# Three products per eighth instead of four in the experts' gate/up stage of a decoder step

## The chip, the cores and the metric

One Trainium2 chip, one core of it. The metric is the device time of one execution in microseconds (us), from launch to the last output. The kernel before takes 2096.15 us, the median of 3 runs.

## The reference

One step of a one-layer hybrid decoder for 512 prompt tokens and 8 sample tokens, all in float32: three token mixers (stick-breaking attention, gated DeltaNet, cross-attention), their merge, an output projection with a norm, then a mixture of experts with a second norm. The change lies in the experts. Each of the 520 tokens goes to 8 of 64 experts, and an expert computes for its rows:

```python
D_MODEL, N_EXPERTS, TOP_K, D_EXPERT = 1024, 64, 8, 256

def expert_block(args):
    tok, e = args
    xb = x_pad[tok]
    h = jax.nn.silu(xb @ w_exp_gate[e]) * (xb @ w_exp_up[e])
    return h @ w_exp_down[e]
```

## The kernel before

The program is a row of phases with a barrier between them; `phase_moe` is the one that matters here. It takes the 64 experts one after the other, each with room for `CAP` = 96 token rows, and has a path for overflow rows that is entered only if an expert has more. Loops are unrolled by `NW` = 4 experts, whose weights lie in four buffer pairs `WG` (gate and up, 2 MB) and `WD` (down, 1 MB); the token buffers `xt` and the result banks go in two sets.

For one expert, in the order of the work:

- SP requests the weights of expert n+4 as soon as expert n's gate/up products are done (`expert_gate_up`, L1490), and the down weights when its down product is done (`expert_down`, L1494).
- POOL gathers the 96 rows by indirect DMA (L1795), VectorE transposes them into `xt` (L1971): 128 partitions hold a slice of the 1024 inputs, `KC` = 8 eighths lie behind each other, with 96 token columns in each.
- TensorE runs the gate/up products (`gate_up_products`), 8 eighths accumulating into one bank. The 256 gate columns are cut in two halves, and the up columns too. The first half of each (`gate0`, `up0`) is computed with the tokens stationary (128x96) and 128 weight columns moving, so the result has tokens as rows (L1860). The second half (`gate1`, `up1`) is computed with the weights stationary (128x128) and the 96 token columns moving, so the result is already transposed (L1859; the very last one is L1862). In each eighth the order is gate1, gate0, up1, up0; in the last eighth up0 comes ahead of up1.
- ScalarE takes silu of both gate halves (L1924, L1925), VectorE multiplies by the up halves (L1977, L1978).
- The row half of h is transposed by TensorE (L1866) and copied (L1974); then the down product runs, four products of 512 columns (L1871), and ScalarE copies the rows out (L1928), which POOL scatters (L1800).

TensorE's own order is written by hand: transpose of h for expert u, gate/up of expert u+1, down of expert u. So the activations of expert u+1 run while TensorE does the down product of expert u. In the trace each of these float32 products is two records, each with its own weight load (PEld).

The lines that the prediction also draws on lie elsewhere: L222 (input projection, 260 moving columns), L862 (DeltaNet, 128-wide weights and 64 moving columns) and L1559 (the shared expert in `phase_route`, whose moving operand `wgu[:, :, k, :]` is two runs of 256 floats).

Of the kernel before, what the change touches and what calls it, by code (L numbers as in the profile page):

```python
# [19 lines left out]
P = 128  # L20
D = 1024
KC = D // P
# [28 lines left out]
CAP = 96  # L51
# [1679 lines left out]
def phase_moe(nc, g, x):  # L1731
# [10 lines left out]
    s_gu, s_d, WG, WD = g.s_gu, g.s_d, g.WG, g.WD  # L1742
    s_y = [g.sem(f"moe_y{i}_stored") for i in range(2)]
    with ExitStack() as ctx:
        sb = lambda n, sh: ctx.enter_context(nc.sbuf_tensor("moe_" + n, sh, F32))
        xg, xt = [sb(f"x{i}", [P, XG, DQ]) for i in range(NW)], [sb(f"xt{i}", [P, KC, CAP]) for i in range(2)]
# [10 lines left out]
        gate0, up0 = (lambda b: g.PS[0:CAP, 2 + b, 0:P]), (lambda b: g.PS[0:CAP, 2 + b, P:2 * P])  # L1757
        gate1, up1 = (lambda b: g.PS[:, 2 + b, 2 * P:2 * P + CAP]), (lambda b: g.PS[:, 2 + b, 3 * P:3 * P + CAP])
        BODY = NE // NW - 1

        @block.sync
        def _(sp):

            sp.dma_start(hrow, g.h_dram[0:SEQ, :].rearrange("(t p) d -> p t d", p=P)).then_inc(s["residual_rows"], 16)
            sp.dma_start(hsmp[:, :], g.h_dram[SEQ:T, :]).then_inc(s["residual_rows"], 16)
            with sp.Fori(0, BODY) as i:
                for b in range(NW):
                    sp.wait_ge(s["gu_done"], i * NW + b + 1)
                    expert_gate_up(sp, x, WG[b], bass.ds(i * NW + NW + b, 1), s_gu[b])
                    sp.wait_ge(s["y_done"], i * NW + b + 1)  # L1770
                    expert_down(sp, x, WD[b], bass.ds(i * NW + NW + b, 1), s_d[b])

            total = sp.value_load(g.over[0:1, NE:NE + 1], min_val=0, max_val=NOV)
            sp.wait_ge(s["y_done"], NE)
            sp.sem_inc(s["o_y"], 1)
            with sp.If(total > 0):
                with sp.Fori(0, NOV) as i:
                    with sp.If(total > i):
                        e = sp.value_load(g.over[0:1, bass.ds(i, 1)], min_val=0, max_val=NE - 1)
                        sp.wait_ge(s["o_y"], i + 1)  # L1780
                        expert_gate_up(sp, x, WG[0], bass.ds(e, 1), s["o_w"])
                        expert_down(sp, x, WD[0], bass.ds(e, 1), s["o_w"])
# [68 lines left out]
        @block.tensor  # L1851
        def _(pe):
            def gate_up_products(b, w):

                for k in range(KC):
                    for j, (row_major, col_major) in enumerate(((gate0(b), gate1(b)), (up0(b), up1(b)))):
                        first, last = k == 0 and j == 0, k == KC - 1 and j == 1
                        if not last:
                            nc.tensor.matmul(col_major, WG[w][:, j, k, P:2 * P], xt[b][:, k, :], start=first, stop=False)  # L1859
                        nc.tensor.matmul(row_major, xt[b][:, k, :], WG[w][:, j, k, 0:P], start=False, stop=False)  # L1860
                        if last:
                            ins = nc.tensor.matmul(col_major, WG[w][:, j, k, P:2 * P], xt[b][:, k, :], start=False, stop=True)  # L1862
                return ins

            def h_transpose(b):
                return nc.tensor.transpose(g.PS[:, 4, 0:CAP], hh[b][:, :], g.ident[0:CAP, 0:CAP])  # L1866

            def down_products(b, w):
                for j in (1, 0):
                    for h in range(2):  # L1870
                        ins = nc.tensor.matmul(rows_of(b)[:, h, :], ht[b][:, j, :], WD[w][:, j, h * 512:(h + 1) * 512], start=j == 1, stop=j == 0)  # L1871
                return ins

            def gate_up(i, u):
                pe.wait_ge(s_gu[u % NW], i * 32 + 32 * (u // NW + 1))
                pe.wait_ge(s["xt_copied"], i * NW + u + 1)
                pe.wait_ge(s["h_ready"], i * NW + u + 1)
                gate_up_products(u % 2, u % NW).then_inc(s["gu_done"], 1)

            def h_t(i, u):  # L1880
                pe.wait_ge(s["h_ready"], i * NW + u + 3)
                h_transpose(u % 2).then_inc(s["ht_done"], 1)

            def down(i, u):
                pe.wait_ge(s_d[u % NW], i * 16 + 16 * (u // NW + 1))
                pe.wait_ge(s["ht_copied"], i * NW + u + 1)
                if not isinstance(i, int) or i * NW + u >= 2:
                    pe.wait_ge(s["y_copied"], i * NW + u - 1)
                down_products(u % 2, u % NW).then_inc(s["y_done"], 1)

            gate_up(0, 0)
            for u in range(NW):
                h_t(0, u)
                gate_up(0, u + 1)
                down(0, u)
            with pe.Fori(1, BODY) as i:
                for u in range(NW):
                    h_t(i, u)
                    gate_up(i, u + 1)
                    down(i, u)  # L1900
            for u in range(NW):
                h_t(BODY, u)
                if u + 1 < NW:
                    gate_up(BODY, u + 1)
                down(BODY, u)

            total = pe.value_load(g.over[0:1, NE:NE + 1], min_val=0, max_val=NOV)
            pe.wait_ge(s["y_copied"], NE)
            with pe.If(total > 0):
                with pe.Fori(0, NOV) as i:  # L1910
                    with pe.If(total > i):
                        pe.wait_ge(s["o_xtc"], i + 1)
                        pe.wait_ge(s["o_w"], i * 48 + 48)
                        gate_up_products(0, 0).then_inc(s["o_gu"], 1)
                        pe.wait_ge(s["o_h"], i + 1)
                        h_transpose(0).then_inc(s["o_ht"], 1)
                        pe.wait_ge(s["o_htc"], i + 1)
                        pe.wait_ge(s["o_yc"], i + 1)
                        down_products(0, 0).then_inc(s["o_y"], 1)
# [381 lines left out]
```

## Time and profile before

| | us |
|---|---|
| median of 3 runs (2094.99 to 2102.04) | 2096.15 |
| the profiled execution, its own time | 2099.45 |
| its span, first to last instruction | 2097.7 |
| TensorE busy in it | 1869.2 |
| weight loader busy | 1449.5 |
| VectorE / ScalarE / GpSimd busy | 651.1 / 279.7 / 436.4 |
| L1860, L1859, L1871 matmuls busy | 384.7, 349.3, 230.4 |

The page shows one profiled execution, whose 2099.45 us lie 1.75 above its span. PE is TensorE's matmuls, PEld its weight loads, which overlap them. Matmuls are pipelined and the ends of their records are modelled, so the distance from start to start tells more than a record's length. A row of the order-of-time view merges equal instructions: its start is the first one's start, its length reaches to the last one's end, and xN says how many they are.

### The profile page before, as it was taken

The page shows a single profiled execution, that of the slowest core. Times are in us where ns is not written, and L with a number is a line of the kernel's source. Part 1 is how long each engine was busy: PE and PEld are TensorE (multiplying, and loading weights), DVE is VectorE, ACT ScalarE, POOL GpSimd, SP SyncE. Part 2 cuts the span into 40 slices and gives each one's busy share as a digit, 9 for nine tenths or more (in the row PEclk, how much of TensorE's full clock was granted, in tenths as well). Part 3 has the DMA queues.
Part 4 walks back from the last instruction along what each step waited for, and adds up shares of the span by engine and source line. Part 5 has one row for each costly group of instructions (what it writes and reads, how often), then busy time and mean ns, then how long its engine had stood idle before and what let it go on. Part 6 is the DMA issues. An engine that isn't in the chain of part 4 may idle for free. (4 is left out here: it accounts for less than half of the span.)

```text
span 2097.7 us, 26469 instructions
## 1 busy us (share of the span) xinstructions
PE 1869.2 (89%) x10287; PEld 1449.5 (69%) x10287; DVE 651.1 (31%) x1081; ACT 279.7 (13%) x514; POOL 436.4 (21%) x579
## 2 busy tenths in 40 slices
PE   7999988778779777799899989399999999999968
PEld 6888745447778776596788545177777777777743
DVE  1101034363444443864003333332222222222216
ACT  0000004324211112000100010101111111111111
POOL 1000001100222321000000002664444444444300
PEclk9999997979878877858799988799999999999989
DMA  3222320011000003833332125169999999999927
GB/s 122 80 71 69 102 84 0 0 40 41 0 1 1 0 1 84 263 113 108 103 140 81 60 108 240 51 256 351 361 367 361 366 365 360 358 355 358 356 100 315
DMA packets 104792, 345.84 MB, mean 165 GB/s; under 512 B 18173, under 2 KB 38709, under 8 KB 85524
## 3 DMA queue, kind: packets, MB, share of 16 engines
q1 hardware_dynamic: 84348, 302.36, 39.8%
q0 software_dynamic: 19840, 42.54, 5.6%
q8 instruction: 38, 0.62, 0.1%
q10 hardware_dynamic: 544, 0.13, 0.0%
q14 instruction: 22, 0.18, 0.0%
HBM read 327.23 MB, written 34.07 MB: 172 GB/s over the span
## 5 line engine op out<-in xcount | busy, mean ns | idle before, releaser
L1860 PE MATMUL PS<-w_gu,moe_xt 128*96 128x128 f32 x2048 | 384.7, 275 | 0.0
L1859 PE MATMUL PS<-moe_xt,w_gu 128*128 128x96 f32 x1920 | 349.3, 264 | 13.4 <-DVE moe_xt L1971 13.4
L1859 PEld LDWEIGHTS PS<-moe_xt,w_gu 128*128 128x128 f32 x1920 | 292.3, 193 | 31.5 <-issue 31.5
L1860 PEld LDWEIGHTS PS<-w_gu,moe_xt 128*96 128x96 f32 x2048 | 255.7, 166 | 0.0
L222 PE MATMUL PS<-XT,in_w 128*128 128x260 f32 x1024 | 227.3, 386 | 9.1 <-DMA in_w<-in_w_in 9.1
L1871 PE MATMUL PS<-w_d,moe_ht 128*96 128x512 f32 x512 | 230.4, 593 | 0.4 <-issue 0.4
L222 PEld LDWEIGHTS PS<-XT,in_w 128*128 128x128 f32 x1024 | 196.8, 192 | 39.4 <-issue 9.3
L1795 POOL DMA_INDIRECT moe_x<-scratch_h,moe_gcol x192 | 194.8, 1015 | 97.0 <-POOL moe_gcol L1788 54.5
L1871 PEld LDWEIGHTS PS<-w_d,moe_ht 128*96 128x96 f32 x512 | 78.8, 164 | 102.9 <-issue 102.9
L1977 DVE TENSOR_TENSOR moe_h<-moe_sg,PS 96x128 f32<-96x128 f32 x64 | 18.1, 283 | 349.5 <-ACT moe_sgt L1925 349.5
L1800 POOL DMA_INDIRECT scratch_expert_rows<-moe_y,moe_scol x64 | 60.7, 948 | 288.2 <-DVE moe_xt L1971 163.0
L1971 DVE STREAM_TRANSPOSE moe_xt<-moe_x 128x768 f32<-128x768 f32 x64 | 100.4, 1570 | 6.8 <-DMA moe_x<-scratch_h,moe_gcol 6.8
L1928 ACT ACTIVATE moe_y<-PS 96x1024 f32<-96x1024 f32 x64 | 65.3, 1020 | 196.5 <-PE PS L1871 196.5
L233 DVE COPY PT<-PS 128x520 f32 (+1 forms) x32 | 22.4, 700 | 213.2 <-PE PS L222 213.2
L1359 PE MATMUL PS<-OT,branch_w 128*128 128x260 f32 x384 | 84.4, 383 | 1.4 <-PEq L2176 1.4
L990 POOL TENSOR_TENSOR gdn_MS<-gdn_MT,LM 128x1024 f32<-128x1024 f32 x24 | 59.6, 2483 | 120.6 <-ACT gdn_Y L965 57.6
L484 POOL TENSOR_SCALAR_AFFINE_SELECT sb_sp<-sb_sp 128x128 f32<-128x128 f32 x32 | 9.4, 331 | 352.7 <-DVE sb_sp L468 352.7
L1359 PEld LDWEIGHTS PS<-OT,branch_w 128*128 128x128 f32 x384 | 73.1, 190 | 12.7 <-issue 1.8
L606 PE MATMUL PS<-XT,VT 128*128 128x260 f32 x256 | 67.9, 428 | 14.7 <-ACT PT L617 9.9
L606 PEld LDWEIGHTS PS<-XT,VT 128*128 128x128 f32 x256 | 55.0, 218 | 30.4 <-ACT PT L617 11.7
L1621 POOL MEMSET rt_SC<- 128x64 f32 x1 | 0.2, 151 | 361.0 <-POOLq L2176 361.0
L840 PE MATMUL PS<-gdn_X,gdn_MS 128*128 128x128 f32 x384 | 59.4, 307 | 17.4 <-DVE gdn_X L921 9.7
(405 smaller groups left out, 2374.4 us busy)
## 6 DMA issues: line engine op xcount, KB each, us to landing
w_gu<-in_w_exp_gate SPq DMA_DIRECT2D x64, 1024.0 KB, 9.5
w_gu<-in_w_exp_up SPq DMA_DIRECT2D x64, 1024.0 KB, 12.3
w_d<-in_w_exp_down SPq DMA_DIRECT2D x64, 1024.0 KB, 6.5
in_w<-in_w_in SPq DMA_DIRECT2D x16, 1024.0 KB, 5.7
fin_row<-scratch_expert_rows SPq DMA_DIRECT2D x16, 1024.0 KB, 21.2
PT<-in_cache_sb_k SPq DMA_DIRECT2D x32, 256.0 KB, 5.8
PT<-in_cache_sb_v SPq DMA_DIRECT2D x32, 256.0 KB, 2.9
VT<-in_w_in POOLq DMA_DIRECT2D x4, 1024.0 KB, 7.1
```

Source lines behind the costliest of these rows:

```text
L222: ins = nc.tensor.matmul(g.PS[:, 2 * c + h, 0:TH], W[b][:, k, c * P:(c + 1) * P], g.XT[:, k, h * TH:(h + 1) * TH], start=k == 0, stop=k == ...
L606: ins = self.nc.tensor.matmul(g.PS[:, self.bank + h, 0:TH], g.GW[c // 2 % 2][:, k, (c % 2) * P:(c % 2 + 1) * P], g.XT[:, k, h * TH:(h + 1) ...
L840: ins = nc.tensor.matmul(two(0)[:, h, :], MS[p][:, h, :], X[:, h, :], start=True, stop=True)
L990: pool.tensor_tensor(MS[p][:, :, :], MT[:, :, :], g.LM[:, bass.ds(i * 2 + p + 1, 1), :].to_broadcast([P, H, P]), ALU.mult).then_inc(s["ms_ ...
L1359: ins = nc.tensor.matmul(g.PS[:, 2 * (n % 3) + h, 0:TH], W[br][:, c, j * P:(j + 1) * P], g.OT[:, 4 * br + c, h * TH:(h + 1) * TH], start=c ...
L1795: pool.indirect_dma_start(out=xg[u][:, q, :], out_offset=None, in_=h_quarters, in_offset=bass.IndirectOffsetOnAxis(ap=gcol[u][:, q:q + 1], ...
L1800: pool.indirect_dma_start(out=g.y_dram, out_offset=bass.IndirectOffsetOnAxis(ap=scol[b][0:CAP, :], axis=0), in_=yy[b][:, :], in_offset=Non ...
L1859: nc.tensor.matmul(col_major, WG[w][:, j, k, P:2 * P], xt[b][:, k, :], start=first, stop=False)
L1860: nc.tensor.matmul(row_major, xt[b][:, k, :], WG[w][:, j, k, 0:P], start=False, stop=False)
L1871: ins = nc.tensor.matmul(rows_of(b)[:, h, :], ht[b][:, j, :], WD[w][:, j, h * 512:(h + 1) * 512], start=j == 1, stop=j == 0)
L1928: return nc.scalar.activation(yy[b][:, :].rearrange("p (b n) -> p b n", b=2), rows_of(b), ACT.Copy)
L1971: return nc.vector.transpose(xt[b][:, :, :].rearrange("p k (q j) -> p q k j", j=32), xg[u][:, :, :].rearrange("p q (i k) -> p q k i", k=KC))
```

## The change

In each eighth, the two products with the tokens stationary (gate0 and up0, 128 moving columns each) become one product with 256 moving columns, which lie in two runs of 128 floats of `WG`. The order in an eighth is now gate1, the wide product, up1, in the last eighth as well. Lines from here on move up by three: L1859 becomes L1856 (gate1) and L1859 (up1), L1860 becomes L1857, L1866 becomes L1863, L1871 becomes L1868.

```diff
@@
             def gate_up_products(b, w):
 
                 for k in range(KC):
-                    for j, (row_major, col_major) in enumerate(((gate0(b), gate1(b)), (up0(b), up1(b)))):
-                        first, last = k == 0 and j == 0, k == KC - 1 and j == 1
-                        if not last:
-                            nc.tensor.matmul(col_major, WG[w][:, j, k, P:2 * P], xt[b][:, k, :], start=first, stop=False)
-                        nc.tensor.matmul(row_major, xt[b][:, k, :], WG[w][:, j, k, 0:P], start=False, stop=False)
-                        if last:
-                            ins = nc.tensor.matmul(col_major, WG[w][:, j, k, P:2 * P], xt[b][:, k, :], start=False, stop=True)
+                    nc.tensor.matmul(gate1(b), WG[w][:, 0, k, P:2 * P], xt[b][:, k, :], start=k == 0, stop=False)
+                    nc.tensor.matmul(g.PS[0:CAP, 2 + b, 0:2 * P].rearrange("p (j f) -> p j f", j=2), xt[b][:, k, :],
+                                     WG[w][:, :, k, 0:P], start=False, stop=False)
+                    ins = nc.tensor.matmul(up1(b), WG[w][:, 1, k, P:2 * P], xt[b][:, k, :], start=False, stop=k == KC - 1)
                 return ins
```

TensorE, from the transpose of h into the first eighth of the next expert, before (the size is that of the result: `128x96` is a weight-stationary product, `96x128` a token-stationary one):

```order
L1866 MATMUL PS<-ident,moe_h1 128x96
L1859 MATMUL PS<-moe_xt0,w_gu2 128x96
L1860 MATMUL PS<-w_gu2,moe_xt0 96x128
L1859 MATMUL PS<-moe_xt0,w_gu2 128x96
L1860 MATMUL PS<-w_gu2,moe_xt0 96x128
L1859 MATMUL PS<-moe_xt0,w_gu2 128x96
```

and the same place now, with one row of the second eighth as above:

```order
L1863 MATMUL PS<-ident,moe_h1 128x96
L1856 MATMUL PS<-moe_xt0,w_gu2 128x96
L1857 MATMUL PS<-w_gu2,moe_xt0 96x256
L1859 MATMUL PS<-moe_xt0,w_gu2 128x96
L1856 MATMUL PS<-moe_xt0,w_gu2 128x96
```

Before, the two kinds alternate; now L1859 (up1) and the next L1856 (gate1), both weight-stationary, stand behind each other.

TensorE at the end of an expert's gate/up products, with the down product of the expert before it (four products) and the next transpose, before:

```order
L1859 MATMUL PS<-moe_xt1,w_gu1 128x96
L1860 MATMUL PS<-w_gu1,moe_xt1 96x128 x2
L1862 MATMUL PS<-moe_xt1,w_gu1 128x96
L1871 MATMUL PS<-w_d0,moe_ht0 96x512 x4
L1866 MATMUL PS<-ident,moe_h1 128x96
```

and now:

```order
L1856 MATMUL PS<-moe_xt1,w_gu1 128x96
L1857 MATMUL PS<-w_gu1,moe_xt1 96x256
L1859 MATMUL PS<-moe_xt1,w_gu1 128x96
L1868 MATMUL PS<-w_d0,moe_ht0 96x512 x4
L1863 MATMUL PS<-ident,moe_h1 128x96
```

Here the two token-stationary products already stood behind each other and become one; the down product and the transpose keep their places.

## Rows read from the trace of the kernel before

**Rows 1.** The page, parts 1 and 2: engines' busy time, and TensorE's clock by slices.
```profile
PE 1869.2 (89%) x10287; PEld 1449.5 (69%) x10287; DVE 651.1 (31%) x1081; ACT 279.7 (13%) x514; POOL 436.4 (21%) x579
...
PEclk9999997979878877858799988799999999999989
```

**Rows 2.** Busy by stretch: stretch, length, PE, PEld, DVE, ACT, POOL, granted clock, DMA share, GB/s.
```profile
1364.50:1375.10 10.60, 9.64 (x64) 9.47 (x64) 2.04 (x3) 0.41 (x2) 7.20 (x9) 0.73 0.14 38
1375.10:2019.30 644.20, 644.18 (x4599) 508.99 (x4600) 142.55 (x256) 89.12 (x188) 270.51 (x364) 1.00 0.92 344
```

**Rows 3.** L1866, transpose of h: ns min/median/max, then first and last start.
```profile
L1866 PE MATMUL PS<-ident,moe_h x64: 247/248/308, 1375.1 to 2019.3; 96*128 96x96 f32 x64
```

**Rows 4.** The page, part 5, two groups of the expert stage: busy us, mean ns.
```profile
L1860 PE MATMUL PS<-w_gu,moe_xt 128*96 128x128 f32 x2048 | 384.7, 275 | 0.0
...
L1871 PE MATMUL PS<-w_d,moe_ht 128*96 128x512 f32 x512 | 230.4, 593 | 0.4 <-issue 0.4
```

**Rows 5.** Weight loader in order of time, start of an expert: start, length, instruction.
```profile
1385.41 0.30 PEld L1859 LDWEIGHTS PS<-moe_xt,w_gu 128*128 128x128 f32 x2 [0.29 <-issue]
1385.63 0.25 PEld L1860 LDWEIGHTS PS<-w_gu,moe_xt 128*96 128x96 f32 x2
1385.83 0.30 PEld L1859 LDWEIGHTS PS<-moe_xt,w_gu 128*128 128x128 f32 x2
1386.05 0.25 PEld L1860 LDWEIGHTS PS<-w_gu,moe_xt 128*96 128x96 f32 x2
```

**Rows 6.** Weight loader, end of the same expert's products and its down product.
```profile
1391.06 0.25 PEld L1860 LDWEIGHTS PS<-w_gu,moe_xt 128*96 128x96 f32 x2
1391.25 0.30 PEld L1859 LDWEIGHTS PS<-moe_xt,w_gu 128*128 128x128 f32 x2
1391.48 0.47 PEld L1860 LDWEIGHTS PS<-w_gu,moe_xt 128*96 128x96 f32 x4
1391.89 0.30 PEld L1862 LDWEIGHTS PS<-moe_xt,w_gu 128*128 128x128 f32 x2
1392.11 0.25 PEld L1871 LDWEIGHTS PS<-w_d,moe_ht 128*96 128x96 f32 x2
1392.63 0.16 PEld L1871 LDWEIGHTS PS<-w_d,moe_ht 128*96 128x96 f32 x1 [0.27 <-issue]
1393.06 0.16 PEld L1871 LDWEIGHTS PS<-w_d,moe_ht 128*96 128x96 f32 x1 [0.27 <-issue]
...
1395.20 0.14 PEld L1866 LDWEIGHTS PS<-ident,moe_h 96*128 96x128 f32 x1 [0.27 <-issue]
1395.63 0.30 PEld L1859 LDWEIGHTS PS<-moe_xt,w_gu 128*128 128x128 f32 x2 [0.29 <-issue]
```

**Rows 7.** Weight loader at L862, and that line's load lengths in ns.
```profile
594.28 1.87 PEld L862 LDWEIGHTS PS<-PT,gdn_XT 128*128 128x128 f32 x16
...
L862 PEld LDWEIGHTS PS<-PT,gdn_XT x64: 191/192/193, 594.3 to 810.1; 128*128 128x128 f32 x64
```

**Rows 8.** L222's records in order of time, its group's mean, and L1559's records.
```profile
109.64 10.68 PE L222 MATMUL PS<-XT,in_w 128*128 128x260 f32 x48
...
L222 PE MATMUL PS<-XT,in_w 128*128 128x260 f32 x1024 | 227.3, 386 | 9.1 <-DMA in_w<-in_w_in 9.1
...
1274.50 8.75 PE L1559 MATMUL PS<-rt_wgu,XT 128*128 128x512 f32 x20
```

**Rows 9.** ScalarE and VectorE after an expert's gate/up products.
```profile
1392.39 0.27 ACT L1924 ACTIVATE moe_sg<-PS 96x128 f32<-96x128 f32 x1 [5.77 <-PE PS L1862]
...
1393.04 0.24 DVE L1978 TENSOR_TENSOR moe_ht<-moe_sgt,PS 128x96 f32<-128x96 f32 x1
```

**Rows 10.** Weight loader in the first expert, at the lower clock.
```profile
1364.84 0.44 PEld L1860 LDWEIGHTS PS<-w_gu,moe_xt 128*96 128x96 f32 x2
1365.21 0.55 PEld L1859 LDWEIGHTS PS<-moe_xt,w_gu 128*128 128x128 f32 x2
1365.64 0.44 PEld L1860 LDWEIGHTS PS<-w_gu,moe_xt 128*96 128x96 f32 x2
```

## The prediction

> **What bounds the kernel now.** I began with the page's engine shares and its slices [rows 1]: TensorE is busy 89% of the span, and in the last third, where the experts run, its clock stands at 9, so nearly full. Next came the busy times by stretch [rows 2]: from the first transpose of h (1375.10) to the last (2019.30) PE is busy 644.18 of 644.20 us at a granted clock of 1.00, the 2.4 GHz level, while the weight loader (PEld) is busy 509 us and the 16 DMA engines 0.92. So TensorE sets the pace, and the DMA stands close behind. L1866 runs once per expert, 64 times between those two moments [rows 3], so an expert takes (2019.3 - 1375.1) / 63 = 10.225 us. The reader should see that every tenth of a microsecond in one expert's TensorE stream is paid 64 times, and that the others' work is cover until 0.92 x 10.225 = 9.41 us, where the DMA would take over.
>
> But "PE busy" does not say what TensorE is busy with. In the trace a product is two records, each with its weight load: L1860 has 2048 records, which is 64 experts x 16 products x 2 [rows 4]. The loader's own order of time shows the pace [rows 5]. The two 128-wide loads of a product with the weights stationary (L1859) start 0.22 us before the next product's load; the two 96-wide loads of a product with the tokens stationary (L1860) 0.20 us before theirs. At the end of an expert two L1860 products stand together and their four loads take 0.41 us [rows 6], where a lone pair just ahead takes 0.19: so a 96-wide load lasts 0.110 when 128 columns stream ahead of it, and 0.41 - 3 x 0.110, about 0.085, when 96 columns do. All this fits one rule: **from one load's start to the next is the longer of two things, the load's own time, and the streaming of the record just ahead.** A 128-wide load takes 0.111, a 96-wide one at most 0.085; a stream of 96 columns takes at most 0.085, one of 128 columns 0.110.
>
> A pair by this rule is 0.111 + 0.111 + 0.085 + 0.110 = 0.417 us. An eighth is two pairs, 0.835. In the last eighth the order differs (two L1860 products in a row): 0.222 + 0.085 + 0.110 + 0.110 + 0.110 + 0.222 = 0.859. Seven and one make 7 x 0.835 + 0.859 = 6.704, and the rows show 1392.11 - 1385.41 = 6.70 [rows 5, 6]. The rest, 1395.63 - 1392.11 = 3.52, is the down product and the transpose of h, which the change does not touch.
>
> **The change, part by part.** It takes out 8 products per expert: 16 of 64 records, each with a 96-wide load. It adds 128 columns to each of the 8 products that stay with the tokens stationary. And it moves the two weight-stationary products of neighbouring eighths, up1 and the next gate1, next to each other.
>
> *The wide product.* The expert stage has no record with 256 columns. L222 streams 260: 48 records in 10.68 us, the last 0.386 long, so (10.68 - 0.386) / 47 = 0.219 apart [rows 8], or 0.2156 for 256 columns. Both records together take 0.431, against 4 x 0.110 for what they replace: a gain of about 0.01 per eighth, no more, because the merged columns must still be streamed. Its operand lies in two runs of 128 floats. Bounds: the shared expert's L1559 reads two separate runs of 256 and keeps (8.75 - 0.593) / 19 = 0.429 per 512 columns, taking the last record's length from L1871 [rows 4, 8]; that is the pace of the contiguous 512 in L1871, 0.43 [rows 6]. So the lower end is no cost. The upper end is that each run is paid as a record of its own, 2 x 0.110. I take no cost, since L1559 is the same kind of access.
>
> *The loads.* Sixteen loads of 0.085 vanish, but they were under streams of 0.085 and 0.110; they end last nowhere. In exchange both records of the wide product cover the loads behind them, with over 0.1 us to spare each.
>
> *The new neighbourhood.* Today, the second record of each weight-stationary product (96 columns) has a 96-wide load of the next product under it: 0.085. After the change, up1's second record has gate1's 128-wide load under it. Bounds: 0.085 if that load is somehow early; 0.112 if it goes as the nearest row. That row is L862, 128-wide loads behind each other with only 64 columns streaming: (1.87 - 0.19) / 15 = 0.112 [rows 7]. I take 0.111, as between the two loads of one L1859 product [rows 5].
>
> *The sum.* An eighth becomes gate1 0.111 + 0.111, wide product 0.085 + 0.216, up1 0.216 + 0.111 = 0.850. Eight make 6.804 against 6.704: **+0.10 us per expert**: +0.0155 in each of seven eighths, -0.0085 in the last, where the old order was worse. Sixty-three experts: 6.3 us. The first runs its first 7 pairs at the lower clock (0.73 over the stretch [rows 2]; a pair is 0.80 us [rows 10]): there two 128-wide loads take 0.43 and the 96-wide pair 0.37, so an eighth goes from 1.60 to about 3 x 0.215 + 0.16 + 2 x 0.43 = 1.665, and with the warm remainder this expert loses about 0.25. In all about **+6.5 us**. An error of 1 ns in each of the six terms is 0.05 us per expert at worst; with errors of both signs I give the sum 5 to 8 us.
>
> *What stays at nothing.* The activations start when the last product is done and both gating products follow at 1393.04 [rows 9]; L1866 needs them at 1395.63 [rows 6], over 2 us later, and between them lies the down product, unchanged. This cover ends only if the down product shrinks below about 1.2 us. The weight requests on the SP queue wait for the end of the gate/up products and come 0.1 us later per expert; the DMA has 0.8 us per expert to spare, and the later pace gives it more. Nothing on POOL's queue moves.
>
> One rule of the Trainium skill speaks for another outcome. The row shows a loader that runs just one record ahead: in the down product each of the 96-wide loads comes 0.43 us after the one before, with 0.27 us of idle loader ahead of it [rows 6]. The Trainium skill, page "TensorE: Matmul & The Clock Gate", section "Part 2: What happens when you issue a matmul", says that TensorE's 64-deep reorder window pulls weight loads ahead of matmuls in flight. Read as several loads ahead, that would make streams alone the bound, and the sum would come out as the first rival has it instead of +6.5; by the row it does not.
>
> **The rivals.**
>
> *The loads get ahead (faster).* If the loader used the wide product's long streams to load more than one set in advance, only streams would count: 4 x 0.084 + 2 x 0.216 = 0.768 per eighth, 6.14 per expert, -0.56 x 64 = -36 us, about 2060, near the DMA's 9.41 us per expert. In a lesser form only gate1's first load gets ahead: 0.824 per eighth, 6.60, -0.11 x 64 = -7 us, about 2089. It decides as soon as up1's second record is followed within 0.085. For: the loader will stand idle over 0.1 us twice per eighth. Against: the idle loader under the down product [rows 6], and today's pair, whose loads and streams each sum to 0.39 but which takes 0.417. Chance 0.06.
>
> *The two runs are not one stream (slower still).* At the upper bound the wide record takes 0.220: 16 x 0.004 x 64 = 4 us more, +10.6, about 2107. Against it stands L1559 [rows 8]. Chance 0.06.
>
> *The change does not do what it says.* The built program has 24 products per expert where there were 32, the wide one as one instruction, so I fold what is left of this into the spread.
>
> **How the numbers follow.** A measurement of this kernel can tell about 0.3%, 6.3 us, from no change. The profiled execution took 2099.45 us, 3.3 above the median of 2096.15; the difference carries over to either. From the median, 2096.15 + 6.5 = 2102.7; from the profiled execution 2106. My own sum has the chance 0.88 and lies just beyond the 0.3%: with 5 to 8 us from the terms and runs that spread from 2094.99 to 2102.04, I split it 0.49 slower, 0.39 within. With the rivals: slower 0.55, same 0.39, faster 0.06. The range goes from 2098, the sum's low end of 5 us less 3 for the spread of the median, to 2108.5, which takes in the second rival and its own spread; the faster cases are left out.
>
> **What would show it.** In the profile after, L1866 should come every 10.32 us instead of 10.225, with PE still busy all the time and the DMA share a little below 0.92. In the loader's order of time, gate1's two loads should take 0.22 to the wide product's, those 0.30, and up1's 0.33 to the next gate1's. The loader's busy time should fall by some 30 of its 509 us [rows 2] without any gain: its sixteen loads fewer per expert leave gaps only under the wide products. I am wrong if the load of gate1 follows up1's second load by 0.085 (the loads get ahead), if the wide records stand over 0.22 apart, or if idle time appears on PE, above all ahead of the gate/up products, which would mean a wait that I have not seen.

## The result, and the profile after

The changed kernel takes 2103.82 us, the median of 20 runs (2098.68 to 2109.05), against 2096.76 of 20 runs of the kernel before: 7.1 us more, a ratio of 1.0032 with a 95% interval of 1.0023 to 1.0041. It is slower by 0.3%, about the amount forecast (+6.5) and within the range; the interval puts the rise between 4.8 and 8.6 us.

The page of the changed kernel, engines and TensorE's clock by slices:

```profile
PE 1877.2 (89%) x9263; PEld 1415.9 (67%) x9263; DVE 650.7 (31%) x1081; ACT 279.7 (13%) x514; POOL 436.9 (21%) x579
...
PEclk9999998979878877857799989799999999999989
```

TensorE's busy time rose by 8.0 us against [rows 1], the loader's fell by 33.6 (1449.5 to 1415.9), and the clock is granted as before but for single slices. So there are fewer weight loads, and the kernel takes more time.

Busy times by stretch: first expert, from the first transpose of h to the last, and the rest. Columns: stretch, length, PE, PEld, DVE, ACT, POOL, granted clock, DMA share, GB/s:

```profile
1366.40:1376.77 10.37, 9.35 (x49) 8.13 (x49) 2.02 (x3) 0.41 (x2) 6.85 (x9) 0.77 0.15 41
1376.77:2027.83 651.06, 651.06 (x3592) 476.38 (x3592) 142.15 (x256) 89.12 (x188) 271.12 (x364) 1.00 0.91 340
2027.83:2105.40 77.57, 49.04 (x111) 20.31 (x109) 36.92 (x41) 12.92 (x37) 2.02 (x3) 0.87 0.68 269
```

The middle stretch has grown from 644.20 us [rows 2] to 651.06, by 6.86; PE is busy all of it at the full clock again, the loader 476 us instead of 509, the DMA 0.91 instead of 0.92. So no wait has been added on TensorE; its own work takes longer. The rest of the difference between the two executions lies in the other parts: the experts begin at 1366.40 instead of 1364.50, the first expert takes 10.37 instead of 10.60, and the tail 77.57 instead of 2097.7 - 2019.3 = 78.4. Together, 1.9 + 6.86 - 0.2 - 0.8 = 7.7, which is the difference of the spans, 2105.4 - 2097.7.

The transpose of h, one per expert (ns min/median/max, first and last start):

```profile
L1863 PE MATMUL PS<-ident,moe_h x64: 247/248/303, 1376.8 to 2027.8; 96*128 96x96 f32 x64
```

From the first to the last, the stretch of 651.06 us above, that is 651.06 / 63 = 10.334 us per expert, where it was 10.225 [rows 3]. (The tenths of such a row leave 0.002 us per expert open; by them alone it is 10.333.) The page's groups for the merged product and the untouched down product (busy us, mean ns):

```profile
L1857 PE MATMUL PS<-w_gu,moe_xt 128*96 128x256 f32 x1024 | 307.3, 382 | 0.0
...
L1868 PE MATMUL PS<-w_d,moe_ht 128*96 128x512 f32 x512 | 230.4, 593 | 0.4 <-issue 0.4
```

The down product has kept its 230.4 us [rows 4]; the merged product has 1024 records where L1860 had 2048.

The weight loader in order of time, start of an expert:

```profile
1387.16 0.30 PEld L1856 LDWEIGHTS PS<-moe_xt,w_gu 128*128 128x128 f32 x2 [0.29 <-issue]
1387.39 0.25 PEld L1857 LDWEIGHTS PS<-w_gu,moe_xt 128*96 128x96 f32 x2
1387.69 0.41 PEld L1859 LDWEIGHTS PS<-moe_xt,w_gu 128*128 128x128 f32 x2
1388.02 0.30 PEld L1856 LDWEIGHTS PS<-moe_xt,w_gu 128*128 128x128 f32 x2
```

These answer to [rows 5]. gate1's two loads (L1856) start 0.23 ahead of the merged product's, those 0.30 ahead of up1's, and up1's (L1859) 0.33 ahead of the next gate1's. An eighth is 1388.02 - 1387.16 = 0.86, or over the seven to 1393.12 (the first row below), 0.851. The end of the same expert:

```profile
1393.12 0.30 PEld L1856 LDWEIGHTS PS<-moe_xt,w_gu 128*128 128x128 f32 x2
...
1393.98 0.25 PEld L1868 LDWEIGHTS PS<-w_d,moe_ht 128*96 128x96 f32 x2
...
1397.07 0.14 PEld L1863 LDWEIGHTS PS<-ident,moe_h 96*128 96x128 f32 x1 [0.27 <-issue]
1397.50 0.19 PEld L1856 LDWEIGHTS PS<-moe_xt,w_gu 128*128 128x128 f32 x1 [0.29 <-issue]
```

From 1387.16 to 1393.98 the eight eighths take 6.82 us, where [rows 5, 6] have 6.70; the rest of the expert, 1397.50 - 1393.98, is 3.52 as it was. The cover that I named still holds: the second gating product starts at 1394.91, and the transpose that needs it has its load at 1397.07:

```profile
1394.91 0.24 DVE L1975 TENSOR_TENSOR moe_ht<-moe_sgt,PS 128x96 f32<-128x96 f32 x1
```

### The profile page after: what moved, and what is told of

Read it like the earlier page. It is cut to its first block and busy times, and to the rows that moved or that the text cites. A ratio compares the mean times of both kernels' runs of the same rounds, so it can differ in the third digit from the quotient of the medians.

```text
span 2105.4 us, 24421 instructions
## 1 busy us (share of the span) xinstructions
PE 1877.2 (89%) x9263; PEld 1415.9 (67%) x9263; DVE 650.7 (31%) x1081; ACT 279.7 (13%) x514; POOL 436.9 (21%) x579
## 5 line engine op out<-in xcount | busy, mean ns | idle before, releaser
L1857 PE MATMUL PS<-w_gu,moe_xt 128*96 128x256 f32 x1024 | 307.3, 382 | 0.0
L222 PE MATMUL PS<-XT,in_w 128*128 128x260 f32 x1024 | 226.1, 384 | 9.1 <-DMA in_w<-in_w_in 9.1
L1868 PE MATMUL PS<-w_d,moe_ht 128*96 128x512 f32 x512 | 230.4, 593 | 0.4 <-issue 0.4
L1859 PEld LDWEIGHTS PS<-moe_xt,w_gu 128*128 128x128 f32 x1024 | 195.6, 191 | 40.3
L222 PEld LDWEIGHTS PS<-XT,in_w 128*128 128x128 f32 x1024 | 195.7, 191 | 39.4 <-issue 9.3
L1856 PE MATMUL PS<-moe_xt,w_gu 128*128 128x96 f32 x1024 | 198.8, 276 | 13.3 <-DVE moe_xt L1968 13.3
L1859 PE MATMUL PS<-moe_xt,w_gu 128*128 128x96 f32 x1024 | 183.7, 261 | 0.0
L1856 PEld LDWEIGHTS PS<-moe_xt,w_gu 128*128 128x128 f32 x1024 | 156.3, 193 | 31.5 <-issue 31.5
L1868 PEld LDWEIGHTS PS<-w_d,moe_ht 128*96 128x96 f32 x512 | 78.7, 164 | 103.0 <-issue 103.0
L1857 PEld LDWEIGHTS PS<-w_gu,moe_xt 128*96 128x96 f32 x1024 | 128.7, 166 | 0.0
L606 PE MATMUL PS<-XT,VT 128*128 128x260 f32 x256 | 72.3, 449 | 11.7 <-ACT PT L617 6.6
```

What stands on the lines that cost most here:

```text
L222: ins = nc.tensor.matmul(g.PS[:, 2 * c + h, 0:TH], W[b][:, k, c * P:(c + 1) * P], g.XT[:, k, h * TH:(h + 1) * TH], start=k == 0, stop=k == ...
L606: ins = self.nc.tensor.matmul(g.PS[:, self.bank + h, 0:TH], g.GW[c // 2 % 2][:, k, (c % 2) * P:(c % 2 + 1) * P], g.XT[:, k, h * TH:(h + 1) ...
L1856: nc.tensor.matmul(gate1(b), WG[w][:, 0, k, P:2 * P], xt[b][:, k, :], start=k == 0, stop=False)
L1857: nc.tensor.matmul(g.PS[0:CAP, 2 + b, 0:2 * P].rearrange("p (j f) -> p j f", j=2), xt[b][:, k, :], WG[w][:, :, k, 0:P], start=False, stop= ...
L1859: ins = nc.tensor.matmul(up1(b), WG[w][:, 1, k, P:2 * P], xt[b][:, k, :], start=False, stop=k == KC - 1)
```

## The experiments

Two theories stood against each other. **Neighbourhood**: what costs is that up1 and the next gate1, both with a 128-wide weight load, have become neighbours, while merging as such gives a little back. **Merging**: the wide product itself is slow, through its length, its two runs or its place. The signs for products below: A is weight-stationary (gate1, up1), B token-stationary (gate0, up0), W the merged one. Six of the seven variants were run once. Single runs spread by several microseconds, so they are judged by the distance between transposes of h, which repeats to a few nanoseconds: three of them come to 10.335 us per expert, where the changed kernel has 10.334. In the edits shown, `...` stands for lines left out, the lines taken out among them.

### The neighbours without the merging

Four products per eighth, in the order A B B A, against the kernel before:

```diff
...
+                    nc.tensor.matmul(gate1(b), WG[w][:, 0, k, P:2 * P], xt[b][:, k, :], start=k == 0, stop=False)
+                    nc.tensor.matmul(gate0(b), xt[b][:, k, :], WG[w][:, 0, k, 0:P], start=False, stop=False)
+                    nc.tensor.matmul(up0(b), xt[b][:, k, :], WG[w][:, 1, k, 0:P], start=False, stop=False)
+                    ins = nc.tensor.matmul(up1(b), WG[w][:, 1, k, P:2 * P], xt[b][:, k, :], start=False, stop=k == KC - 1)
```

> Four products per eighth as before, but in the order gate1, gate0, up0, up1 throughout, so up1 and the next gate1 are neighbours without any merged product. Theory (the neighbourhood of two 128-wide loads costs, the merged product gives a little back): seven eighths become 0.859 instead of 0.835, +0.168 us per expert, transpose of h every 10.39 us, +10.8 us in all, about 2107.5 or 1.005 of before; so slower than the merged version. Rival (the merged product is what costs, the order is free): 10.225 us per expert, 1.000 of before.

Measured: 2109.95 us against 2097.69 of before in the same session, a ratio of 1.006 (1.0046 to 1.0073, so 9.6 to 15.3 us more). The transpose of h:

```profile
L1863 PE MATMUL PS<-ident,moe_h x64: 247/248/307, 1371.4 to 2026.3; 96*128 96x96 f32 x64
```

And the loader in order of time, start of an expert:

```profile
1579.36 0.30 PEld L1856 LDWEIGHTS PS<-moe_xt,w_gu 128*128 128x128 f32 x2 [0.29 <-issue]
1579.58 0.25 PEld L1857 LDWEIGHTS PS<-w_gu,moe_xt 128*96 128x96 f32 x2
1579.78 0.27 PEld L1858 LDWEIGHTS PS<-w_gu,moe_xt 128*96 128x96 f32 x2
1580.00 0.30 PEld L1859 LDWEIGHTS PS<-moe_xt,w_gu 128*128 128x128 f32 x2
1580.22 0.30 PEld L1856 LDWEIGHTS PS<-moe_xt,w_gu 128*128 128x128 f32 x2
```

(2026.3 - 1371.4) / 63 = 10.395 us per expert, +0.17 as expected. up1's loads (L1859) start 0.22 before gate1's (L1856), and gate1's 0.22 before gate0's. In the rows the longer time shows at up0 (L1858), whose two loads take 0.22 where a pair of 96-wide loads took 0.20 [rows 5]: by the rule, neither of them lies under a short stream any more, and the short stream of up1's second record now has gate1's 128-wide load under it. Not a column and not a load differs from the kernel before; the order alone costs 10.7 us over 63 experts. Merging then takes back (10.395 - 10.334) x 63 = 3.8 us.

### The merging without the neighbours

The kernel before, with W in the last eighth alone, where a 96-wide load follows up1:

```diff
...
+                    nc.tensor.matmul(gate1(b), WG[w][:, 0, k, P:2 * P], xt[b][:, k, :], start=k == 0, stop=False)
+                    if k < KC - 1:
...
+                    else:
+                        nc.tensor.matmul(g.PS[0:CAP, 2 + b, 0:2 * P].rearrange("p (j f) -> p j f", j=2), xt[b][:, k, :],
+                                         WG[w][:, :, k, 0:P], start=False, stop=False)
+                        ins = nc.tensor.matmul(up1(b), WG[w][:, 1, k, P:2 * P], xt[b][:, k, :], start=False, stop=True)
```

> As before, but gate0 and up0 are merged in the last eighth alone, where up1 is followed by the down product's 96-wide load. Theory: merging without the neighbourhood gains: 4 x 0.110 become 2 x 0.216, -0.009 us per expert, 10.216 instead of 10.225, -0.6 us in all, too little for a timing but visible in the order of time. Rival (merging costs as such): 10.24 us per expert or more.

Measured: 2096.47 us in one run. The transpose of h:

```profile
L1868 PE MATMUL PS<-ident,moe_h x64: 247/248/303, 1372.5 to 2016.3; 96*128 96x96 f32 x64
```

And the loader in the last eighth (L1862 is W):

```profile
1419.32 0.30 PEld L1856 LDWEIGHTS PS<-moe_xt,w_gu 128*128 128x128 f32 x2
1419.54 0.25 PEld L1862 LDWEIGHTS PS<-w_gu,moe_xt 128*96 128x96 f32 x2
1419.84 0.41 PEld L1864 LDWEIGHTS PS<-moe_xt,w_gu 128*128 128x128 f32 x2
1420.17 0.25 PEld L1873 LDWEIGHTS PS<-w_d,moe_ht 128*96 128x96 f32 x2
```

(2016.3 - 1372.5) / 63 = 10.219. The tenths of the row leave 0.002 open, so this lies below 10.225, by about the gain expected, and cannot be 10.24. The last eighth takes 1420.17 - 1419.32 = 0.85, where [rows 6] have 1392.11 - 1391.25 = 0.86. So merging alone costs nothing here, and gains about what the sum of streams says. It is too little to show in the time of a run.

### One run of 256 instead of two of 128

Against the changed kernel:

```diff
-                                     WG[w][:, :, k, 0:P], start=False, stop=False)
+                                     WG[w][:, 0, k, :].rearrange("p (j f) -> p j f", j=2), start=False, stop=False)
```

> As the changed kernel, but the merged product reads one run of 256 floats (all gate columns) instead of two runs of 128, so the first half of the up columns is not computed. Theory (two runs are one stream): nothing changes, 10.333 us per expert, the merged product's loads 0.30 ahead of up1's. Rival (two runs are paid apart): the merged records get up to 4 ns shorter, 10.27 us per expert, 4 us less in all.

Measured: 2102.08 us in one run. The transpose of h:

```profile
L1863 PE MATMUL PS<-ident,moe_h x64: 247/248/303, 1372.1 to 2023.2; 96*128 96x96 f32 x64
```

And the group of W's records (busy us, mean ns):

```profile
L1857 PE MATMUL PS<-w_gu,moe_xt 128*96 128x256 f32 x1024 | 307.2, 382 | 0.0
```

(2023.2 - 1372.1) / 63 = 10.335, and a mean of 382 ns for W's records as in the changed kernel. The loader starts W's loads 0.30 ahead of up1's here too (1579.36 - 1579.06 in one expert). The two runs of 128 floats in W stream as one; the second rival of the prediction is out.

### A narrower load for gate1

Against the changed kernel:

```diff
-                    nc.tensor.matmul(gate1(b), WG[w][:, 0, k, P:2 * P], xt[b][:, k, :], start=k == 0, stop=False)
+                    n = P if k == 0 else CAP
+                    nc.tensor.matmul(gate1(b)[0:n], WG[w][:, 0, k, P:P + n], xt[b][:, k, :], start=k == 0, stop=False)
```

> As the changed kernel, but gate1 loads 96 weight columns instead of 128 in eighths 1 to 7, with the same 96 columns streaming, so 32 of the features of its half get only the first eighth's sum. Theory (the load's width sets the pace there): up1's second record has a load of 0.085 under it instead of 0.111, and gate1's first record too: -0.052 in seven eighths, 9.97 us per expert, -23 us against the changed kernel, about 2080, with the DMA share up to 0.94. Rival (two products of the same kind behind each other cost as such, whatever the load): no more than gate1's own 0.026 goes, 10.15 us per expert.

Measured: 2078.62 us in one run, 19 below the kernel before and 25 below the changed one; it leaves out part of the products, so it is a test and not a faster kernel. The transpose of h:

```profile
L1864 PE MATMUL PS<-ident,moe_h x64: 247/248/303, 1371.7 to 1999.3; 96*128 96x96 f32 x64
```

The loader at the start of an expert (L1857 is gate1, 128 wide in eighth 0 and 96 after):

```profile
1570.99 0.30 PEld L1857 LDWEIGHTS PS<-moe_xt,w_gu 128*128 128x128 f32 x2 [0.29 <-issue]
1571.22 0.25 PEld L1858 LDWEIGHTS PS<-w_gu,moe_xt 128*96 128x96 f32 x2
1571.52 0.41 PEld L1860 LDWEIGHTS PS<-moe_xt,w_gu 128*128 128x128 f32 x2
1571.85 0.25 PEld L1857 LDWEIGHTS PS<-moe_xt,w_gu 128*96 128x96 f32 x2
1572.02 0.25 PEld L1858 LDWEIGHTS PS<-w_gu,moe_xt 128*96 128x96 f32 x2
1572.32 0.41 PEld L1860 LDWEIGHTS PS<-moe_xt,w_gu 128*128 128x128 f32 x2
```

The whole stretch of the experts, with the columns as above:

```profile
1371.70:1999.30 627.60, 627.57 (x3592) 452.89 (x3592) 142.36 (x256) 89.09 (x188) 270.21 (x364) 1.00 0.93 353
```

(1999.3 - 1371.7) / 63 = 9.962 us per expert. With the 96-wide load two gate1 loads take 1572.02 - 1571.85 = 0.17 instead of 0.23. The products are neighbours of the same kind still, and as many columns stream; only the load's width has changed, and with it the rows of gate1's result. The rival would have left 10.15. TensorE stays busy throughout, with the DMA at 0.93 (0.94 at most was expected).

### More columns beside the same load

Against the changed kernel:

```diff
-                    ins = nc.tensor.matmul(up1(b), WG[w][:, 1, k, P:2 * P], xt[b][:, k, :], start=False, stop=k == KC - 1)
+                    m = P if k < KC - 1 else CAP
+                    flat = xt[b][:, :, :].rearrange("p k c -> p (k c)")[:, k * CAP:k * CAP + m]
+                    ins = nc.tensor.matmul(g.PS[:, 2 + b, 3 * P:3 * P + m], WG[w][:, 1, k, P:2 * P], flat, start=False, stop=k == KC - 1)
```

> As the changed kernel, but up1 streams 128 columns instead of 96 in eighths 0 to 6 (32 of the next eighth's token columns ride along into bank columns that nobody reads). Theory (beside a 128-wide load of 0.111, a stream of 96 columns leaves about 0.026 of array time unused in each of up1's records): the extra columns cost nothing, 10.33 to 10.35 us per expert. Rival (streams set the pace and the loads are hidden): two records of 0.026 more in seven eighths, +0.36, 10.70 us per expert, +23 us in all.

Measured: 2101.57 us in one run. The transpose of h:

```profile
L1865 PE MATMUL PS<-ident,moe_h x64: 248/248/304, 1371.4 to 2022.5; 96*128 96x96 f32 x64
```

The loader from W of eighth 0 on (L1861 is up1):

```profile
1578.35 0.25 PEld L1857 LDWEIGHTS PS<-w_gu,moe_xt 128*96 128x96 f32 x2
1578.66 0.41 PEld L1861 LDWEIGHTS PS<-moe_xt,w_gu 128*128 128x128 f32 x2
1578.98 0.30 PEld L1856 LDWEIGHTS PS<-moe_xt,w_gu 128*128 128x128 f32 x2
1579.21 0.25 PEld L1857 LDWEIGHTS PS<-w_gu,moe_xt 128*96 128x96 f32 x2
```

The group of the widened up1:

```profile
L1861 PE MATMUL PS<-moe_xt,w_gu 128*128 128x128 f32 x896 | 172.6, 274 | 0.0
```

(2022.5 - 1371.4) / 63 = 10.335. A third more columns stream in 896 records, and an expert takes as long as in the changed kernel, to the 0.002 that the row leaves open; up1's loads are 0.32 ahead of gate1's, where they were 0.33. The rival by which streams set the pace and loads are hidden would have needed 10.70.

### The neighbours at another place

W first, then gate1, then up1, in eighths 1 to 7, against the changed kernel:

```diff
...
+                    if k == 0:
+                        nc.tensor.matmul(gate1(b), WG[w][:, 0, k, P:2 * P], xt[b][:, k, :], start=k == 0, stop=False)
...
+                    if k > 0:
+                        nc.tensor.matmul(gate1(b), WG[w][:, 0, k, P:2 * P], xt[b][:, k, :], start=k == 0, stop=False)
```

> As the changed kernel, but in eighths 1 to 7 the merged product comes first, then gate1, then up1, so the two weight-stationary products are neighbours inside an eighth and not across its edge. Theory (neighbours of 128-wide loads cost, wherever they stand): 10.333 us per expert as in the changed kernel. Rival (the edge between eighths costs, by another address or buffer): 10.15 to 10.25 us per expert.

Measured: 2108.91 us in one run. The transpose of h:

```profile
L1866 PE MATMUL PS<-ident,moe_h x64: 247/248/306, 1378.7 to 2029.8; 96*128 96x96 f32 x64
```

And the loader in eighth 1 (W is L1858, gate1 L1861, up1 L1862):

```profile
1586.33 0.25 PEld L1858 LDWEIGHTS PS<-w_gu,moe_xt 128*96 128x96 f32 x2
1586.63 0.41 PEld L1861 LDWEIGHTS PS<-moe_xt,w_gu 128*128 128x128 f32 x2
1586.96 0.30 PEld L1862 LDWEIGHTS PS<-moe_xt,w_gu 128*128 128x128 f32 x2
1587.18 0.25 PEld L1858 LDWEIGHTS PS<-w_gu,moe_xt 128*96 128x96 f32 x2
```

(2029.8 - 1378.7) / 63 = 10.335, as in the changed kernel. The 0.30, 0.33, 0.22 are the same three distances in another order; the edge between eighths has no cost of its own. The single run's time is high because the first transpose came at 1378.7, 7 us later than in the variant above (1371.4). That lies ahead of the expert loop, and this execution had the lower clock for longer: 0.902 granted over its span, against 0.909 there. Why it had was not tried.

### Merging in every second eighth

Eighths alternate between A W A and B A B A, against the changed kernel:

```diff
...
+                    if k % 2 == 0:
...
+                    else:
+                        nc.tensor.matmul(gate0(b), xt[b][:, k, :], WG[w][:, 0, k, 0:P], start=False, stop=False)
+                        nc.tensor.matmul(gate1(b), WG[w][:, 0, k, P:2 * P], xt[b][:, k, :], start=k == 0, stop=False)
+                        nc.tensor.matmul(up0(b), xt[b][:, k, :], WG[w][:, 1, k, 0:P], start=False, stop=False)
+                        ins = nc.tensor.matmul(up1(b), WG[w][:, 1, k, P:2 * P], xt[b][:, k, :], start=False, stop=k == KC - 1)
```

> Merged product in the even eighths only (gate1, merged, up1), alternation in the odd ones (gate0, gate1, up0, up1), so 128-wide loads are neighbours at three places of an expert instead of seven. Theory: an even eighth with its neighbour 0.8515, an odd one 0.836, 4 x 1.6875 = 6.75 against 6.704 before and 6.81 in the changed kernel: 10.27 us per expert, +3 us against before. Rival (the merged product costs, at four places of eight): 10.28; the places of the waits in the loader's order of time tell the two apart.

Measured: 2099.03 us in one run. The transpose of h:

```profile
L1869 PE MATMUL PS<-ident,moe_h x64: 247/248/307, 1371.8 to 2018.6; 96*128 96x96 f32 x64
```

And the loader from up1 of eighth 0 (L1860) over gate0 of eighth 1 (L1862) to its up1 (L1865) and the next gate1 (L1857):

```profile
1577.69 0.41 PEld L1860 LDWEIGHTS PS<-moe_xt,w_gu 128*128 128x128 f32 x2
1578.02 0.25 PEld L1862 LDWEIGHTS PS<-w_gu,moe_xt 128*96 128x96 f32 x2
1578.22 0.30 PEld L1863 LDWEIGHTS PS<-moe_xt,w_gu 128*128 128x128 f32 x2
...
1578.63 0.30 PEld L1865 LDWEIGHTS PS<-moe_xt,w_gu 128*128 128x128 f32 x2
1578.86 0.30 PEld L1857 LDWEIGHTS PS<-moe_xt,w_gu 128*128 128x128 f32 x2
```

(2018.6 - 1371.8) / 63 = 10.267, the 10.27 expected. Behind up1 of eighth 0 stands gate0, whose pair of loads takes 0.20 as in the kernel before; behind up1 of eighth 1 stands gate1, and the neighbourhood is back. In this run the two theories lay too near in the total to be told apart; that the sum comes out for a mixed order is what it adds.

## Why the prediction was right

**The bound.** TensorE's stream, paid 64 times, with no wait: as read. In the two traces 63 experts x (10.334 - 10.225) = 6.9 us, and the medians of 20 runs differ by 7.1. That this counts as slower and not as within the noise was a near thing: the prediction put the limit at 0.3%, gave the two 0.55 and 0.39, and the rise is 0.32%, with an interval from 0.23%.

**The new neighbourhood.** The term that decided was up1's second record, with gate1's load of 0.111 under it instead of one of 0.085. The loader's rows show it, and four runs pin it down: the order without the merging costs 10.7 us, a narrower load takes the cost away, more columns beside the same load are free, and the place in the eighth is indifferent.

**The wide product.** Forecast 0.431 for both records; up1's first load comes 0.30 after W's own, as said. The size of the whole was a little low: +0.10 per expert forecast, +0.109 measured, 0.6 us in all, inside the 5 to 8 that the terms allowed. The sum carries half nanoseconds that its terms do not show: eight times 0.850 are 6.800, and the 6.804 is eight times the 0.8505 that lies behind its +0.0155. An eighth came to 0.851, and the eight to 6.82; which of the six terms was short, rows of a hundredth cannot tell.

**The last eighth.** I put its -0.0085 down to an old order that was "worse". The size holds, the reason does not: by the rule, the order A B B A costs only where an A follows, as in the first experiment, and in the last eighth a 96-wide load of the down product follows. What is left is the merged product's own gain at the one place with no such neighbour, as the run with merging in the last eighth alone suggests. No run has the alternation up to the end.

**The first expert.** Forecast about +0.25 at the lower clock. Its eighths there do take what I summed, 1.62 and 1.65 us against 1.665:

```profile
1366.40 0.50 PEld L1856 LDWEIGHTS PS<-moe_xt,w_gu 128*128 128x128 f32 x2 [13.61 <-issue]
...
1368.02 0.55 PEld L1856 LDWEIGHTS PS<-moe_xt,w_gu 128*128 128x128 f32 x2
...
1369.67 0.55 PEld L1856 LDWEIGHTS PS<-moe_xt,w_gu 128*128 128x128 f32 x2
```

But the stretch became shorter, 10.37 us at a granted clock of 0.77, because the full clock came back earlier in this execution: at the granted clocks 0.73 and 0.77, an estimate of the time at the lower level is 2 x 0.27 x 10.60 = 5.7 us before and 2 x 0.23 x 10.37 = 4.8 now. Why it did was not tried. So this small term had the wrong sign in the profiled execution. It is luck that the total came so near to +6.5: the 63 experts took 0.6 us more than forecast and the first 0.5 less.

**The loads that vanish.** Sixteen loads per expert fewer, the loader 33 us less busy (some 30 forecast), and no gain: they had ended last nowhere.

**The rivals.** That loads get ahead: the loader stood idle under W and still began gate1's load only one record ahead, 0.11 after up1's second (up1's two loads take 0.33, of which 0.22 are W's second stream). The sentence of the Trainium skill ("TensorE: Matmul & The Clock Gate", section "Part 2: What happens when you issue a matmul") on loads pulled ahead holds here for one load, and the reading of it as several fails; the trace decides. That two runs are paid apart: refuted by the run with one run of 256. That the order of products is free, the rival of the first experiment: refuted by it.

No version here that computes the whole result is measurably faster than the kernel before. Merging in the last eighth alone is ahead by under 0.01 us per expert. From the rule one would argue, without having tried every order, that with two A and one W per eighth an A must often stand behind an A, so alternation is the better use of both.

## What to carry to other kernels

When a matmul's weight load takes longer than the columns streamed beside it (here 0.111 us against at most 0.085), the order of the products can count more than their number: here the order cost 10.7 us, and merging gave back 3.8. Set a product with a narrow load behind one with few columns. Before you merge matmuls, sum for each record the longer of its own stream and the load behind it; loads that disappear from under a longer stream give nothing back. Look at the starts in the loader's order of time: a busy matmul engine may be streaming for only part of that time, as up1's records were, which took 32 more columns at no cost. All this was seen with float32 products at the 2.4 GHz level.

## What the hardware showed that was not expected

The rule is exact to a degree that was not expected. With two load widths and four stream lengths (128-wide 0.111, 96-wide at most 0.085; 96 columns at most 0.085, 128 at 0.110, 256 at 0.216, 512 at 0.429) it gave the time per expert of the changed kernel and of all seven variants within 0.015 us; the variants built on the changed kernel were reckoned from its measured 10.333. And the slack of up1's records beside the 128-wide load is really free: 32 more columns left an expert at 10.335 us, where the changed kernel has 10.334.
